# Pooling and second branch begun in other orders, another ending, outputs stored by the sync queue

**Profile.** The page is one execution under the profiler, slowest core; times in us unless marked ns, Lnnn a source line. Parts: engine busy times, 40 slices in busy tenths (PEclk is TensorE's granted clock), DMA queues, the critical chain, the costliest instruction groups (busy, mean ns, idle before and its releaser), DMA issues.

```text
span 2191.4 us, 47652 instructions
## 1 busy us (share of the span) xinstructions
PE 2126.4 (97%) x17408; PEld 2098.0 (96%) x17408; DVE 1471.2 (67%) x2348; ACT 1139.0 (52%) x1672; POOL 157.4 (7%) x295
## 2 busy tenths in 40 slices
PE   7999999999999999899999989999999999999995
PEld 6999999999999999899999988999999999999995
DVE  6788778888688988445445674986666766444443
ACT  4565665666545554334344454665665665433333
POOL 1000000000002332000000000001111110000000
PEclk9999999999999999999999999999999999999998
DMA  6555554555557998455556555468888887555551
GB/s 245 182 177 191 182 177 158 182 179 186 168 173 224 316 293 278 139 180 182 179 177 208 182 217 210 153 193 291 280 278 289 275 281 249 180 183 177 181 181 71
DMA packets 123107, 451.78 MB, mean 206 GB/s; under 512 B 15929, under 2 KB 16057, under 8 KB 121465
## 3 DMA queue, kind: packets, MB, share of 16 engines
q1 hardware_dynamic: 99648, 362.92, 48.5%
q0 software_dynamic: 23376, 87.69, 12.8%
HBM read 427.87 MB, written 23.99 MB: 206 GB/s over the span
## 4 chain that ended last, share of the span: by engine, by line
PE 90%; DVE 5%; ACT 2%; issue 1%; DMA 1%; SPq 0%; POOL 0%; DVEq 0%; ACTq 0%; POOLq 0%
PE G L371 25%; PE G L372 25%; PE G L373 25%; PE M L371 4%; PE M L372 3%; PE M L373 3%; DVE sb_wlo L1313 2%; DMA sb_raw<-in_wstream 1%; ACT sb_whi L817 1%; PE M L458 1%; PE M L468 1%; ACT sb_resid L1065 1%; DVE sb_resid L1809 0%; DVE sb_resid L1808 0%; DVE sb_resid L1594 0%
## 5 line engine op out<-in xcount | busy, mean ns | idle before, releaser
L1313 DVE TENSOR_TENSOR sb_wlo<-sb_raw,sb_whi 128x1024 fp32r<-128x1024 f32 x688 | 836.2, 1223 | 637.3 <-ACT sb_whi L817 636.5
L817 ACT ACTIVATE sb_whi<-sb_raw 128x1024 fp32r<-128x1024 f32 x688 | 721.6, 1057 | 763.6 <-PE G L373 630.5
L371 PE MATMUL G<-sb_xH,sb_whi 128*128 128x264 f32 (+1 forms) x3072 | 880.6, 287 | 18.9 <-DVE sb_wlo L1313 18.9
L373 PE MATMUL G<-sb_xH,sb_wlo 128*128 128x264 f32 (+1 forms) x3072 | 876.0, 285 | 0.0
L372 PE MATMUL G<-sb_xL,sb_whi 128*128 128x264 f32 (+1 forms) x3072 | 875.7, 285 | 0.0
L371 PEld LDWEIGHTS G<-sb_xH,sb_whi 128*128 128x128 f32 x3072 | 581.8, 189 | 25.8 <-issue 19.6
L372 PEld LDWEIGHTS G<-sb_xL,sb_whi 128*128 128x128 f32 x3072 | 581.7, 189 | 0.1
L373 PEld LDWEIGHTS G<-sb_xH,sb_wlo 128*128 128x128 f32 x3072 | 581.6, 189 | 0.0
L372 PE MATMUL G<-sb_hL,sb_whi 128*128 128x264 f32 x704 | 200.4, 285 | 0.0
L373 PE MATMUL G<-sb_hH,sb_wlo 128*128 128x264 f32 x704 | 200.0, 284 | 0.0
L371 PE MATMUL G<-sb_hH,sb_whi 128*128 128x264 f32 x704 | 199.5, 283 | 0.0
(11 more groups left out here) (359 smaller groups left out, 2958.4 us busy)
## 6 DMA issues: line engine op xcount, KB each, us to landing
sb_raw<-in_wstream SPq DMA_DIRECT2D x688, 512.0 KB, 3.7
sb_st<-in_state_ssd POOLq DMA_DIRECT2D x32, 512.0 KB, 5.9
out_new_ssd_s<-sb_st POOLq DMA_DIRECT2D x32, 512.0 KB, 3.7
sb_tmp<-in_state_ssd POOLq DMA_DIRECT2D x34, 256.0 KB, 5.0
sb_cumbc<-scr_cum POOLq DMA_DIRECT2D x8, 1024.0 KB, 5.0
sb_resid<-in_state_ssd POOLq DMA_DIRECT2D x30, 256.0 KB, 4.6
sb_kc<-in_kc POOLq DMA_DIRECT2D x2, 2048.0 KB, 11.3
sb_vc<-in_vc POOLq DMA_DIRECT2D x2, 2048.0 KB, 10.5
```

Of the source, the lines that this page charges most:

```text
L371: pe.matmul(out, w, kH, start=start, stop=False)
L373: return pe.matmul(out, wlo[:, slot, col:col + P], kH, start=False, stop=stop)
L817: act.activation(whi[:, slot, :], raw[:, slot, :], ACT.Copy).then_inc(hi_ready, 1)
L1313: dve.tensor_tensor(wlo[:, slot, :], raw[:, slot, :], whi[:, slot, :].bitcast(F32), ALU.subtract)\
```

**Old kernel.**

| what | value |
|---|---|
| time, median of 3 runs | 2194.26 us (2192.28 to 2195.16) |
| the profiled execution's own time | 2192.91 us |
| its span in the trace | 2191.4 us |
| TensorE (PE) busy | 2126.4 us, 97% |
| VectorE (DVE), ScalarE (ACT) busy | 1471.2 us, 1139.0 us |
| TensorE's share of the chain that ended last | 90%, VectorE 5%, ScalarE 2% |
| starts of VectorE's splits after the scan | 599.36, 604.61, 610.54, 615.79 (three together), 623.32 us |
| a pair of windows 16 on VectorE between them | about 4.1 us |
| ScalarE begins to round the last unit before the second branch's square | 871.55 us |
| the samples' base ready (VectorE's product with `zsamp`) | 875.85 us |
| the last residual on VectorE begins | 2164.15 us |

**Computes.**

```python
def decoder_layer(x, mk, mv, pool_buf, conv_buf, ssd_state, start_pos, lp):
    mix, new_pool_buf, new_conv_buf, new_state = token_mixer(x, lp, pool_buf, conv_buf, ssd_state, start_pos)
    x = layer_norm(ALPHA * x + mix, lp['ln_mix_g'], lp['ln_mix_b'])
    ca = memory_attention(x, mk, mv, lp['w_mq'], lp['w_mo'])
    x = layer_norm(ALPHA * x + ca, lp['ln_mem_g'], lp['ln_mem_b'])
    f = swiglu(x, lp['w_ffn_gate'], lp['w_ffn_up'], lp['w_ffn_down'])
    x = layer_norm(ALPHA * x + f, lp['ln_ffn_g'], lp['ln_ffn_b'])
    return x, new_pool_buf, new_conv_buf, new_state

# token_mixer: branch A is a causal pooling (windows 2, 4, 8, 16) and two projections,
# branch B is an SSD scan with a gate and a grouped RMS norm, and its projection
    merged = jax.nn.sigmoid(g_pool) * branch_a + jax.nn.sigmoid(g_ssd) * branch_b

def layer_norm(x, g, b):
    mu = jnp.mean(x, axis=-1, keepdims=True)
    var = jnp.mean(jnp.square(x - mu), axis=-1, keepdims=True)
    return (x - mu) * lax.rsqrt(var + LN_EPS) * g + b
```

**Change tried.** The pooling's second event splits two units ahead of it where it was one, and the third again two (`ahead`). In the second branch's first gate block the sum of the samples' squares stands after the second unit instead of the first; ScalarE loads the square root's table ahead, and both engines put one split before and one between the steps of the samples' chain, and two after it, where all four stood before it. The last unit multiplies all of its first tile ahead of its second tile, with a semaphore between them, and each tile has its own residual and squares; the sums of the first 14 tiles are folded from two columns of tiles to one while the last unit runs. VectorE takes the mean away from two chunks before the reciprocal is there, and does gain and bias of the last two tiles itself. The sync queue issues the eight stores in place of GpSimd.

```diff
@@ -167,7 +167,7 @@
-        e.ahead = max(e.end + RING, SPLIT_IN_SSD + min(n + 1, 3))
+        e.ahead = max(e.end + RING, SPLIT_IN_SSD + min(2 * n + 1, 5))
         if e.kind == "proj":
@@ -357,6 +357,14 @@
                 for k in range(RING):
                     load(i * RING, k)
+            for c in range(8):
+                if c < 7:
+                    sp.wait_ge(s["xn_ready"], 16 + c + 1)
+                else:
+                    sp.wait_ge(s["zn_ready"], 13)
+                sp.dma_start(o["yT"][:, c * 2 * T:(c + 1) * 2 * T], flat(resid[:, 2 * c:2 * c + 2, :]))\
+                    .then_inc(s["y_out"], 16)
+            sp.wait_ge(s["y_out"], 16 * 8)
@@ -372,23 +380,30 @@
                 return pe.matmul(out, wlo[:, slot, col:col + P], kH, start=False, stop=stop)
-            def unit(plan):
+            def unit(plan, half_done=None):
...
                 slot = u.k % RING
                 pe.wait_ge(lo_ready, u.add() + RING)
-                for p in plan:
+                for n, p in enumerate(plan):
                     last = mm3(slot, *p)
+                    if half_done and 2 * (n + 1) == len(plan):
+                        last.then_inc(half_done, 1)
                 last.then_inc(used, 1)
-            def block_units(H, L, kts, out, n=T, between=None, before=None):
+            def block_units(H, L, kts, out, n=T, between=None, before=None, half_done=None):
...
                     if before:
                         before(q // 4)
+                    order = [(kk, j) for kk in range(4) for j in range(2)]
+                    by_tile = half_done if q == kts - 4 else None
+                    if by_tile:
+                        order = [(kk, j) for j in range(2) for kk in range(4)]
                     unit([(kk * BLK + j * P, H[:, q + kk, 0:n], L[:, q + kk, 0:n], out[j][:, 0:n],
-                           q + kk == 0, q + kk == kts - 1) for kk in range(4) for j in range(2)])
+                           q + kk == 0, q + kk == kts - 1) for kk, j in order], half_done=by_tile)
                     if between:
@@ -557,7 +572,7 @@
             def sample_squares(q):
-                if q == 0:
+                if q == 1:
                     pe.wait_ge(s["ssq_ready"], 1)
@@ -609,20 +624,21 @@
                     pe.matmul(STAT[n][k][:, 0:T], ones[:, :], SUMS[n][:, k, 0, :], start=True, stop=True).then_inc(s[name], 1)
-            def ln_sums(n):
...
+            def last_sums():
+
+                def add(k, tile, start=False, stop=False):
+                    return pe.matmul(STAT[2][k][:, 0:T], ones[:, :], tile, start=start, stop=stop)
+                for k in range(2):
+                    pe.wait_ge(s["dsum_ready"], 4 + k + 1)
+                    add(k, SUMS[2][:, k, 0, :], start=True)
+                for j in range(2):
+                    pe.wait_ge(s["res_ready"], 24 + j)
+                    sums_done = add(0, resid[:, KT - 2 + j, :], stop=j == 1)
+                    if j == 1:
+                        sums_done.then_inc(s["ln_sum"], 1)
+                    pe.wait_ge(s["dsq_ready"], 24 + j)
+                    squares_done = add(1, SQUARES[2][:, 1, j, :], stop=j == 1)
+                squares_done.then_inc(s["ln_sq"], 1)
@@ -790,7 +806,7 @@
                 pair(0, 1, ready=lambda q: pe.wait_ge(s["x_lo"], 8 + q + 1))
             project(2, hH, hL, FT, 0, lambda q: pe.wait_ge(s["h_lo"], 4 * (q + 1)))
-            ln_sums(2)
+            last_sums()
             assert t["unit"].now() == N_UNITS, (t["unit"].now(), N_UNITS)
@@ -984,20 +1000,23 @@
                     high(e)
-            def sample_norm():
+            def sqrt_table():
+                act.activation(eps[:, 2:3], eps[:, 1:2], ACT.Sqrt)
+
+            def sample_sd():
...
                 act.wait_ge(s["sy_ready"], 2)
                 act.activation(srstd, srstd, ACT.Sqrt, scale=1.0 / (XPG * P), bias=eps[:, 0:1]).then_inc(s["ssd_ready"], 1)
+
+            def sample_high():
                 act.wait_ge(s["sy_ready"], 3)
...
                                CS[:, :, :].rearrange("p (g b) i -> p g i b", g=GROUPS), ACT.Copy).then_inc(s["syh_ready"], 1)
-            def gate(norm=None):
-
-                split(4)
-                if norm:
-                    norm()
+            def gate(splits=4):
+
+                split(splits)
                 finished(4)
@@ -1021,9 +1040,14 @@
                 t["done"].add(4)
+            sqrt_table()
+            split(1)
             act.wait_ge(s["sy_ready"], 1)
             act.activation(sqs, CS[:, :, :], ACT.Square).then_inc(s["ssq_ready"], 1)
-            gate(norm=sample_norm)
+            split(1)
+            sample_sd()
+            sample_high()
+            gate(splits=2)
             merge()
@@ -1054,14 +1078,11 @@
                 act.activation(RSTD[n][:, :], RSTD[n][:, :], ACT.Sqrt, bias=eps[:, 1:2]).then_inc(s["lsd_ready"], 1)
-            def sqrt_table():
-                act.activation(eps[:, 2:3], eps[:, 1:2], ACT.Sqrt)
-
-            def ln_affine(n, c):
+            def ln_affine(n, c, tiles=4):
                 which = ("mix", "mem", "ffn")[n]
                 act.wait_ge(s["zn_ready"], 4 * n + c + 1)
-                for k in range(4 * c, 4 * c + 4):
+                for k in range(4 * c, 4 * c + tiles):
                     last = act.activation(resid[:, k, :], resid[:, k, :], ACT.Identity, scale=vcol(f"ln_{which}_g", k),
@@ -1280,11 +1301,17 @@
                 if b:
                     ln_squares(2, b - 1)
-            ln_squares(2, 7)
-            ln_mean(2)
+            act.wait_ge(s["dsq_added"], DSQ[2] - DSQ_OF[2] + 5)
+            for j in range(2):
+                act.wait_ge(s["res_ready"], 24 + j)
+                act.activation(SQUARES[2][:, 1, j, :], resid[:, KT - 2 + j, :], ACT.Square).then_inc(s["dsq_ready"], 1)
+            act.wait_ge(s["ln_sum"], 3)
+            act.activation(MEAN[2][:, :], STAT[2][0][:, 0:T], ACT.Copy, scale=1.0 / D_MODEL).then_inc(s["mean_ready"], 1)
+            act.activation(RSTD[2][:, :], STAT[2][0][:, 0:T], ACT.Square, scale=1.0 / D_MODEL).then_inc(s["mean_ready"], 1)
             ln_sd(2)
-            for c in range(4):
+            for c in range(3):
                 ln_affine(2, c)
+            ln_affine(2, 3, tiles=2)
@@ -1673,15 +1700,18 @@
             step(dve.tensor_tensor(CS[:, :, :], CS[:, :, :], xsamp[:, :, :], ALU.add))
             dve.tensor_tensor(CS[:, :, :], CS[:, :, :], zsamp[:, :, :], ALU.mult).then_inc(s["sy_ready"], 1)
+            split(1)
             gated()
...
                 dve.tensor_reduce(srstd, M[0][:, 0:XPG * SG].rearrange("p (s i) -> p s i", i=XPG), AX_X, ALU.add)\
                    .then_inc(s["sy_ready"], 1)
-                step(dve.tensor_tensor(by_group(CS), by_group(CS), per_tile("norm_w"), ALU.mult))
+                weighted = mark(dve.tensor_tensor(by_group(CS), by_group(CS), per_tile("norm_w"), ALU.mult))
+                split(1)
                 dve.wait_ge(s["ssd_ready"], 1)
                 step(dve.reciprocal(srstd, srstd))
+                after(weighted)
                 dve.tensor_tensor(CS[:, :, :], CS[:, :, :], per_sample(srstd), ALU.mult).then_inc(s["sy_ready"], 1)
@@ -1706,9 +1736,9 @@
                        .then_inc(s["mix_lo"], 1)
-            split(4)
             samples_mean()
             samples_low()
+            split(2)
             split(8)
@@ -1738,7 +1768,7 @@
                    .then_inc(s["first_ready"], 1)
-            def add_tiles(n, b, last=6):
+            def add_tiles(n, b):
@@ -1746,11 +1776,8 @@
                 else:
                     after(t["sum_at"].k)
-                ins = dve.tensor_tensor(acc, resid[:, 0:2, :] if b == 1 else acc, resid[:, 2 * b:2 * b + 2, :], ALU.add)
-                if b == last and n == 2:
-                    ins.then_inc(s["dsum_ready"], 1)
-                else:
-                    t["sum_at"].k = mark(ins)
+                t["sum_at"].k = mark(dve.tensor_tensor(acc, resid[:, 0:2, :] if b == 1 else acc,
+                                                       resid[:, 2 * b:2 * b + 2, :], ALU.add))
@@ -2009,20 +2036,55 @@
             dve.wait_ge(s["st_out0"], 16 * 16)
             dve.wait_ge(s["st_out1"], 16 * 16)
-            for b in range(8):
-                split(11 if b < 7 else 7)
+            for b in range(7):
+                split(11)
                 if b == 1:
...
                 finished(11)
                 residual(2, b, PAIRS[b % 2])
-                if 0 < b < 7:
+                if b:
                     add_tiles(2, b)
                 if b >= 2:
                     add_squares(2, b - 1)
+            split(7)
+            add_squares(2, 6)
+            fold(2)
+            for j in range(2):
+                if j == 0:
+                    dve.wait_ge(s["half_down"], 1)
+                else:
+                    finished(11)
+                dve.scalar_tensor_tensor(out=resid[:, KT - 2 + j, :], in0=resid[:, KT - 2 + j, :], scalar=ALPHA,
```

(37 more changed lines are left out.)

**Predicted.** The prediction took TensorE to bound the kernel almost everywhere. Second branch 10.85 us, pooling 1.1 us and ending with stores 4.8 us summed to 16.75 us less, so 2177.5 us, range 2171 to 2184 us.

**Outcome.** Change in run time: -0.96%.

The changed kernel takes 2173.88 us (median; 2170.16 to 2175.32) against 2194.48 us before (median of four runs each): 20.6 us less, ratio 0.9904 with a 95% interval from 0.9892 to 0.9916. The profiled execution after took 2173.75 us.

The account below looks back on a forecast made before the run.

Parts of the forecast that it names:

- the second branch: Second branch's first gate block: TensorE's waits of 1.9 and 7.2 us and the half clock behind go, 10.85 us.
- the pooling: Pooling: earlier splits remove two TensorE waits (3.2 us), but the split at 623.32 us stays; 1.1 us gained.
- the ending's computation: Ending: last values stand near 2180.1 us instead of 2183.96 us, 3.8 us earlier.
- the stores: Ending: output stores issued on the sync queue instead of by GpSimd, 1 us less allowed.
- an earlier mean: Ending: folded sums and the tile-wise last unit bring the mean about 1.3 us earlier.
- subtractions in VectorE's waits: Ending: subtracting before the reciprocal fills VectorE's waits with about 2.5 us of its ten.
- gain and bias of two tiles on VectorE: Ending: this work, moved to VectorE, adds 0.7 us.
- the last term: Ending: the 0.7 us added by gain and bias of two tiles on VectorE.

**Why the prediction was right in its direction, and which of its steps failed.**

The prediction was 2177.5 us (2171 to 2184 us), by 10.85 us in the second branch, 1.1 us in the pooling, 3.8 us in the ending's computation and 1 us for the stores. The time was 2173.88 us, inside the range, 3.6 us below its middle.

The main cause of the measured outcome is the second branch, and that step held. TensorE had waited there 1.9 us for the samples' squares and 7.2 us for the low part of their values, and had then run at half clock; the stage shrank from 87.80 to 76.40 us, 11.4 us for 10.85 us foreseen. With only the four splits put ahead of the samples' chain again, the kernel took 2182.16 us, a wait of 5.8 us came back and the stage grew by 8.59 us. The prediction had the samples' low part ready 1.5 us ahead of the end of TensorE's fourth unit; it was ready at 881.3 us, 1.4 us ahead, and TensorE went from the fourth unit to the next without a gap. The load of the square root's table, 1.28 us, stood in this chain before, and the prediction doesn't name it; it is nearly as long as the margin, but no run moved that load alone. What matters is which split the chain stands behind: the fourth split needs a slot that TensorE frees with its fourth unit (before, that unit ended at 885.8 us, and ScalarE's rounding for the split began at 885.88 us), so a chain behind that split ends only when TensorE is already waiting.

The step that failed by most is the one on the stores. The prediction allowed 1 us for the move to the sync queue. It measured 5.14 us: with the eight stores alone given back to GpSimd the kernel took 2178.0 us, and the stretch from the last rounded unit to the end grew from 30.61 to 35.75 us. Of this 4.40 us are GpSimd's closing DRAIN, which stands on the end's path only while GpSimd is the last engine to finish; with the stores on the sync queue and GpSimd merely waiting for them the kernel took 2177.66 us, and the DRAIN 3.75 us. The trace before showed this stretch: 6.6 us lay between the end of GpSimd's last issue and the end of the span, with no engine busy. The prediction gave 1 us of it to the change and left the rest in place, without asking what filled it, though a store there landed in 2.3 us (median). That 1 us rested on no row of a trace; what the runs show in its place is 4.40 us of DRAIN and 0.74 us of issue and landing.

The step on the pooling was right on the waits and missed the clock. It had the earlier splits remove two waits of 1.16 and 2.03 us and let TensorE come sooner to a split that stays where it is, as VectorE is busy throughout; it counted 1.1 us of gain, which leaves 2.1 us of waiting. One wait of 2.16 us came, but in four of five profiled executions with the new order TensorE then ran at half clock, 16 matmuls in 3.00 us, and the stage took 88.9 us for 88.5 us: 0.4 us lost. In the fifth the clock stayed up and the stage took 87.37 us, a gain of 1.15 us. With the old pooling alone the kernel took 2173.27 us, no different.

The ending's computation was nearly right in size, 4.2 us earlier against TensorE's last unit for 3.8 us foreseen, but not by the terms given, so the closeness is in part luck. These were 1.3 us for an earlier mean and 2.5 us for subtractions in VectorE's waits, less 0.7 us for gain and bias of two tiles on VectorE: 3.1 us, so the 3.8 us leave the last term out. The trace has it off the path: VectorE's two gains end at 2168.87 us, ahead of ScalarE's last at 2169.04 us. The mean did come 1.2 us earlier, 2.65 us instead of 3.89 us after TensorE's last unit, but a subtraction now stood ahead of the variance, and the reciprocal ended 7.2 us after that unit where it had been 7.3 us. All of the gain lies behind the reciprocal: the last value follows after 8.4 us instead of 12.6 us. With the old order alone and the stores on the sync queue the kernel took 2176.02 us and the ending 3.49 us longer; the rest is handed to the stores, which now end close behind one another. Queue and order, each measured alone, add up to 8.63 us for the ending's 8.45 us.

The sum by stages is 11.40 + 8.45 - 0.39 = 19.5 us. The remaining 1.1 us of the two medians' 20.6 us lies within the spread of stages that the change doesn't touch. That the time came out only 3.6 us below the prediction's middle is also a balance of errors: the stores gave 4.1 us more than allowed, the second branch 0.55 us more, and the pooling 1.5 us less.

**What to carry to other kernels.**

Where an engine prepares weights for TensorE a fixed number of units ahead, a chain that TensorE will wait for has to be woven between the preparations, and before the one that waits for TensorE's own progress; count which unit frees its slot. Let the last stores go out on a queue whose engine closes quickly, and let GpSimd reach its end early: look at the closing instructions of each engine, not at busy time alone. Two waits merged into one can cost more than the two did, if TensorE's clock falls behind the one: here the stage took 88.9 us for 88.5 us.

**What the runs showed of the hardware.**

GpSimd's closing DRAIN took 3.75 us where its transfers had long landed (at 1834 us, and at the end with only a wait ahead of it) and 4.40 us right behind stores of its own; the sync queue's took 0.007 us, and VectorE's, ScalarE's and TensorE's lay between 0.78 and 2.92 us. The Trainium skill, "VectorE: DVE Perf Modes", section "The DRAIN you can't avoid", tells two kinds of DRAIN apart, the flush behind a VectorE operation and the runtime's boilerplate of about 12 ns on all five engines. The rows here carry a line of the kernel; the sync queue's 0.007 us is of the second kind's size and GpSimd's 3.75 and 4.40 us are not, so the length of a closing DRAIN is taken from its row.

Waits of equal length met the clock differently. Behind a wait of 2.16 to 2.18 us TensorE fell to half clock (1.2 GHz) in four executions and stayed at 2.4 GHz in a fifth, and behind waits of 1.16 and 2.03 us it stayed up too. So half a clock is not read from a wait's length alone, but from the granted clock of the window behind it.

In the ending after, 14 gains of ScalarE take 7.08 us without a gap from 2161.96 us on: the last 7 us of the ending's chain now run through ScalarE, where VectorE's passes stood before.
